# Fewer streamed columns, more tiled square blocks and a rearranged end in a decoder layer

**Profiler page.** One profiled execution on the slowest core, in us unless ns is written; L12 is line 12 of the kernel. 1 busy time (PEld: TensorE's weight loads), 2 busy tenths in 40 slices (PEclk: granted clock), 3 DMA queues, 4 the chain that ended last, 5 costly groups with the idle time before them and its releaser, 6 DMA issues.

```text
span 328.8 us, 9380 instructions; the slowest of 8 cores (323.1 to 328.8 us)
## 1 busy us (share of the span) xinstructions
PE 308.1 (94%) x4024; PEld 271.2 (82%) x4024; DVE 209.1 (64%) x563; ACT 164.8 (50%) x313; POOL 9.5 (3%) x25
## 2 busy tenths in 40 slices
PE   6699999999999999999999999999699999989992
PEld 5679999989999899899999998879677777766760
DVE  6699796769999997537513403401757676666672
ACT  4697999467593769645502120210643333333353
POOL 1000000200005100000000000000000000000000
PEclk9799999999999999999999999999999898899898
DMA  7994033900127999999809999958999999999501
GB/s 161 317 307 164 3 77 106 320 18 11 56 65 234 314 309 224 247 345 341 285 21 289 328 331 346 328 209 262 301 351 328 345 327 306 332 328 343 178 4 32
DMA packets 25028, 75.63 MB, mean 230 GB/s; under 512 B 5096, under 2 KB 7288, under 8 KB 24604
## 3 DMA queue, kind: packets, MB, share of 16 engines
q1 hardware_dynamic: 24668, 74.00, 71.3%
q0 software_dynamic: 320, 1.05, 1.0%
HBM read 73.13 MB, written 0.87 MB: 225 GB/s over the span
## 4 chain that ended last, share of the span: by engine, by line
PE 68%; DVE 12%; DMA 9%; ACT 5%; issue 3%; SPq 2%; DVEq 0%
PE aux L783 15%; PE pj L783 11%; PE pj L633 6%; PE pj L635 5%; PE pj L634 5%; PE pj L627 5%; DMA w_raw<-in 5%; PE pj L629 5%; PE pj L628 5%; DMA x<-in 4%; PE aux L882 1%; DVE states L1696 1%; DVE states L1697 1%; ACT q_all L1274 1%; DVE w_lo L1509 1%
## 5 line engine op out<-in xcount | busy, mean ns | idle before, releaser
L627 PE MATMUL pj<-h_hi,w_hi 128*128 128x260 f32 x128 | 38.1, 298 | 4.3 <-DVE w_lo L1514 3.8
L629 PE MATMUL pj<-h_hi,w_lo 128*128 128x260 f32 x128 | 36.8, 288 | 0.0
L628 PE MATMUL pj<-h_lo,w_hi 128*128 128x260 f32 x128 | 36.7, 287 | 0.0
L1161 ACT ACTIVATE w_hi<-w_raw 128x1024 fp32r<-128x1024 f32 x25 | 26.4, 1055 | 10.1 <-PE pj L629 5.2
L627 PEld LDWEIGHTS pj<-h_hi,w_hi 128*128 128x128 f32 x128 | 24.8, 193 | 6.5 <-DVE w_lo L1514 4.2
L1425 ACT ACTIVATE mt_u<-mt_u 128x3 f32<-128x3 f32 x22 | 4.5, 206 | 47.6 <-DVE mt_u L1952 47.6
L628 PEld LDWEIGHTS pj<-h_lo,w_hi 128*128 128x128 f32 x128 | 24.7, 193 | 0.3 <-issue 0.2
L629 PEld LDWEIGHTS pj<-h_hi,w_lo 128*128 128x128 f32 x128 | 24.8, 193 | 0.0
L1509 DVE TENSOR_TENSOR w_lo<-w_raw,w_hi 128x1024 fp32r<-128x1024 f32 x19 | 23.1, 1217 | 1.1 <-ACT w_hi L1161 0.9
L783 PE MATMUL aux<-h_own,w_raw 128*64 128x68 f32 (+1 forms) x336 | 16.6, 233 | 2.7 <-issue 2.2
L633 PE MATMUL pj<-w_hi,h_hi 128*128 128x256 f32 x64 | 18.4, 288 | 0.0
(11 more groups left out here) (403 smaller groups left out, 856.1 us busy)
## 6 DMA issues: line engine op xcount, KB each, us to landing
w_raw<-in SPq DMA_DIRECT2D x57, 512.0 KB, 10.6
h_under<-in SPq DMA_DIRECT2D x20, 512.0 KB, 11.4
x_under<-in SPq DMA_DIRECT2D x16, 512.0 KB, 11.4
spare<-in SPq DMA_DIRECT2D x10, 512.0 KB, 11.2
k_after<-in SPq DMA_DIRECT2D x8, 512.0 KB, 11.7
v_after<-in SPq DMA_DIRECT2D x8, 512.0 KB, 12.2
cmat<-in SPq DMA_DIRECT2D x6, 512.0 KB, 13.6
x<-in SPq DMA_DIRECT2D x4, 520.0 KB, 9.4
```

The source lines that it names most:

```text
L627: pe.matmul(out, s_hi, m_hi_, start=first, stop=False)
L628: pe.matmul(out, s_hi, m_lo_, start=False, stop=False)
L629: ins = pe.matmul(out, s_lo, m_hi_, start=False, stop=last)
L1161: nc.scalar.activation(w_pair(n)[0], raw(n), ACT.Copy).then_inc(hi_done, 1)
```

**Timings so far.**

- time, median of 3: 331.22 us (329.14 to 343.88)
- time of the profiled execution: 330.9 us
- its span, slowest core (4): 328.8 us
- spans of the 8 cores: 325.0, 323.1, 327.1, 323.8, 328.8, 324.7, 327.1, 327.8 us
- granted TensorE clock, cores 0 to 7: 0.992, 0.993, 0.981, 0.998, 0.967, 0.973, 0.961, 0.955
- TensorE matmul busy: 308.1 us (94%)
- VectorE, ScalarE busy: 209.1 us, 164.8 us
- DMA: 75.63 MB, mean 230 GB/s

**Reference program.**

```python
x = x + mix @ w_out
x = x + _mem_attend(_rmsnorm(x, g_mem_q), mem_k, mem_v, w_mq, w_mo)

def _conv_ffn(h, prev, w_gate, w_up, conv_w, conv_b, w_down):
    gate_in = h @ w_gate
    buf = concatenate([prev, gate_in], axis=1)
    conv = conv_b
    for j in range(3):
        conv = conv + conv_w[j] * buf[:, j:j + t]
    out = (gelu(conv) * (h @ w_up)) @ w_down
    return out, buf[:, -2:]

x = x + f
y = _rmsnorm(x, g_final)
```

**Modification.** Gate blocks multiply columns 0 to 66 and up blocks 2 to 66. Of the square blocks only those with n % 4 == 3 stay at full width. The warm-up has 17 matmuls in place of 8. The residual is put into the accumulators of the final rows in two parts, before the first gate block and behind it. VectorE reads gate and up in two steps, with the low part of a down block between them; ScalarE rounds the last down block earlier; the second half of the final rows is multiplied by its gain while the root is taken, scaled by ScalarE, and stored from ScalarE's queue.

```diff
-WARM = 8
+WARM = 17
...
-            for b in range(2):
-                eng.wait_ge(y_scaled, b + 1)
-                eng.dma_start(y_out[:, 512 * b:512 * (b + 1)], y_rows[:, 512 * b:512 * (b + 1)]).then_inc(stored, 16)
+            eng.wait_ge(y_scaled, 1)
+            eng.dma_start(y_out[:, 0:512], y_rows[:, 0:512]).then_inc(stored, 16)
...
-            def tiled(out, stationary, moving, first, last, strip=STRIP):
+            def tiled(out, stationary, moving, first, last, strip=STRIP, tokens=slice(0, S)):
 
                 for r in range(0, P, strip):
-                    ins = pe.matmul(out[r:r + strip, 0:S], stationary[:, r:r + strip], moving[:, 0:S], start=first,
-                                    stop=last, skip_group_check=True)
+                    ins = pe.matmul(out[r:r + strip, tokens], stationary[:, r:r + strip], moving[:, tokens],
+                                    start=first, stop=last, skip_group_check=True)
...
-                strip = P if N_OUT <= n < N_FF and n % 2 else STRIP
+                strip = P if N_OUT <= n < N_FF and n % 4 == 3 else STRIP
...
             def direct_half(n, out, moving, half, first):
-                strip = P if n % 2 else STRIP
+                strip = P if n % 4 == 3 else STRIP
...
-            def residual_rows():
-
-                pe.wait_ge(x_added, 4)
-                for kt in range(KT):
+            def residual_rows(b):
+
+                pe.wait_ge(x_added, 3 + b)
+                for kt in range(4 * b, 4 * b + 4):
...
+            residual_rows(0)
             for kind, t in FF_ORDER:
...
-                    direct(n, aux[:, t % 4, 0:NW], h_flat, 3 if t == 0 else 0)
+                    direct(n, aux[:, t % 4, 0:NW], h_flat, 3 if t == 0 else 0, slice(0, SMP + 1))
                     if t == 0:
+                        residual_rows(1)
                         pe.wait_ge(own_reduced, 2)
                         column_sums(aux[:, 3, :], own_sums, own_summed)
...
-                    direct(n, pj[:, 2 + t % 2, 0:NW], h_flat)
+                    direct(n, pj[:, 2 + t % 2, 0:NW], h_flat, tokens=slice(HALO, HALO + OUTS))
                 else:
-                    if t == 0:
-                        residual_rows()
                     down(n, t)
...
             for t in range(FT):
                 if t >= 1:
                     high(SPLIT.index(FF_AT["down", t - 1]))
+                if t == FT - 1:
+                    high(SPLIT.index(FF_AT["down", t]))
                 last_tap(t)
                 if t >= 1:
                     open_gate(t - 1)
-            high(SPLIT.index(FF_AT["down", FT - 1]))
...
+            act.wait_ge(y_gained, 1)
+            act.wait_ge(y_root, 1)
+            nc.scalar.activation(y_rows[:, 512:D], g_rows[:, 512:D], ACT.Copy, scale=y_stat[:, 3:4]).then_inc(
+                y_last, 1)
+            act.wait_ge(y_last, 1)
+            act.dma_start(y_out[:, 512:D], y_rows[:, 512:D]).then_inc(stored, 16)
...
             for t in range(FT):
-                read_tile(t)
+                read_gate(t)
                 if t >= 1:
                     low_of_down(t - 1)
+                read_up(t)
+                if t >= 1:
                     multiply(t - 1)
                 first_taps(t)
...
+            dve.wait_ge(g_loaded, 16)
+            dve.wait_ge(y_squared, 1)
+            tt(g_rows[:, 512:D], pj[0:OUTS, 1, :], g_rows[:, 512:D], ALU.mult).then_inc(y_gained, 1)
             dve.wait_ge(y_root, 1)
-            dve.wait_ge(g_loaded, 16)
-            for b in range(2):
-                half = slice(512 * b, 512 * (b + 1))
-                stt(out=y_rows[:, half], in0=pj[0:OUTS, b, :], scalar=y_stat[:, 3:4], in1=g_rows[:, half], op0=ALU.mult,
-                    op1=ALU.mult).then_inc(y_scaled, 1)
+            stt(out=y_rows[:, 0:512], in0=pj[0:OUTS, 0, :], scalar=y_stat[:, 3:4], in1=g_rows[:, 0:512], op0=ALU.mult,
+                op1=ALU.mult).then_inc(y_scaled, 1)
```

More of the change, by code:

```diff
@@ L398, in build @@
         y_scaled = sem("y_scaled")
+        y_squared = sem("y_squared")
+        y_gained = sem("y_gained")
+        y_last = sem("y_last")
         def col(name, i=0, n=1):
@@ L778, in streamed, with direct @@
                 return flat[:, S * kt:S * kt + NW]
-            def tiled(out, stationary, moving, first, last, strip=STRIP):
+            def tiled(out, stationary, moving, first, last, strip=STRIP, tokens=slice(0, S)):
                 for r in range(0, P, strip):
-                    ins = pe.matmul(out[r:r + strip, 0:S], stationary[:, r:r + strip], moving[:, 0:S], start=first,
-                                    stop=last, skip_group_check=True)
+                    ins = pe.matmul(out[r:r + strip, tokens], stationary[:, r:r + strip], moving[:, tokens],
+                                    start=first, stop=last, skip_group_check=True)
                 return ins
-            def direct(n, out, moving, halves_ready=0):
+            def direct(n, out, moving, halves_ready=0, tokens=slice(0, S)):
                 wait_raw(pe, n)
-                strip = P if N_OUT <= n < N_FF and n % 2 else STRIP
+                strip = P if N_OUT <= n < N_FF and n % 4 == 3 else STRIP
                 for kt in range(KT):
@@ L795, in direct @@
                     ins = tiled(out, raw(n)[:, P * kt:P * (kt + 1)], streamed(moving, kt), kt == 0, kt == KT - 1,
-                                strip)
+                                strip, tokens)
                 return ins.then_inc(direct_done, 1)
@@ L1420, in _ @@
             own_inverse_root(aux[:, 3, :], 2)
+            outs = slice(HALO, HALO + OUTS)
             def last_tap(t):
@@ L1427, in last_tap @@
                     act.wait_ge(a_made, t - 1)
-                nc.scalar.activation(conv[:, c, HALO:S], gate[:, c, HALO:S], ACT.Identity, scale=col("conv_w2", t),
+                nc.scalar.activation(conv[:, c, outs], gate[:, c, outs], ACT.Identity, scale=col("conv_w2", t),
                                      bias=col("conv_b", t)).then_inc(tap2_done, 1)
@@ L1449, in _ @@
             act.wait_ge(split_done, len(SPLIT))
-            order.done(nc.scalar.activation(y_square, pj[0:OUTS, 1, :], ACT.Square, accum_out=y_stat[:, 2:3]))
+            nc.scalar.activation(y_square, pj[0:OUTS, 1, :], ACT.Square, accum_out=y_stat[:, 2:3]).then_inc(
+                y_squared, 1)
+            act.wait_ge(y_squared, 1)
             order.done(nc.scalar.activation(y_stat[:, 3:4], y_stat[:, 2:3], ACT.Ln, scale=1.0 / D,
@@ L1944, in _, with read_gate @@
             outs = slice(HALO, HALO + OUTS)
-            def read_tile(t):
+            def read_gate(t):
                 dve.wait_ge(direct_done, DIRECT.index(FF_AT["gate", t]) + 1)
@@ L1951, in read_tile, with read_up @@
                     dve.wait_ge(tap2_done, t - 1)
-                tt(gate[:, t % 2, :], aux[:, t % 4, 0:S], rinv_gate, ALU.mult).then_inc(gate_done, 1)
+                tt(gate[:, t % 2, 0:SMP + 1], aux[:, t % 4, 0:SMP + 1], rinv_gate[:, 0:SMP + 1], ALU.mult).then_inc(gate_done, 1)
+            def read_up(t):
                 dve.wait_ge(direct_done, DIRECT.index(FF_AT["up", t]) + 1)
-                tt(up[:, t % 2, :], pj[:, 2 + t % 2, 0:S], rinv_own[:, :], ALU.mult).then_inc(up_read, 1)
+                tt(up[:, t % 2, outs], pj[:, 2 + t % 2, outs], rinv_own[:, outs], ALU.mult).then_inc(up_read, 1)
             def first_taps(t):
```

**Estimate beforehand.** TensorE was taken to bound the kernel nearly everywhere, the weight stream close behind in the feed-forward stage. Savings of 4.5 to 5.5 + 0.5 + 1.4 + 0.5, about 7.4 us, less some for clock, gave 324.0 us, range 320.5 to 327.8.

**Effect.** Run time went down by 1.3%.

The changed kernel takes 325.48 us (325.09 to 326.33) against 330.25 us for the kernel before, measured beside it, four executions of each. The ratios and times that follow leave out executions that a disturbance of a die lengthened, here the one of the kernel before that took 343.88 us, beside three of 329.14 to 331.22 us. The ratio is 0.987 with a 95% interval of 0.982 to 0.992, 4.3 us less.

The account below looks back on a forecast made before the run.

Parts of the forecast that it names:

- tiling six more square blocks: Two blocks each in output, query and memory-output projections: 6.7 us of TensorE time, 4.5 to 5.5 us reaching the end.
- fewer columns: Gate saves 1 of 68 columns, up 3 of 68: 1.2 us over 22 tiles, about 0.5 left by the stream.
- a shorter end: Kernel's end: splitting the down block before reading up saves some 0.7 us, sharing the two final row scalings 0.7.
- a warm clock: Longer warm-up fills TensorE's idle time before 11 us, so the clock is not 0.50 at 13 us; counted 0.5 us.
- a gain of over 2%: Whole kernel: faster by over 2% had chance 0.55, within 2% 0.42, slower 0.03.
- its premise that the stream limits the feed-forward stage as much as the matmuls do: Feed-forward stage, undisturbed clock: DMA engines about fully busy from 250 us, so stream limits as much as matmuls.
- A tiled block saves 1.12 us: Square blocks in the projections: a full-width block costs 2.07 us, a tiled one 0.95 us, so tiling saves 1.12 us.
- The stream ends 4.5 us earlier, and TensorE waits for blocks: Earlier TensorE closes a DMA hole around memory-output projection; stream ends 4.5 us earlier, not 6.7; TensorE waits longer for blocks.
- The wait of 2.2 us: TensorE's wait in the profile before, taken as a wait for blocks, forecast to grow longer.
- A denser TensorE loses its clock: Denser tiled blocks lower the clock from the projections, longer in feed-forward, with stream end unchanged: 332 us; slower had chance 0.03.

**Why the forecast of 324.0 us was near but too low.**

The forecast was 7 us less than before, by tiling six more square blocks (6.7 us of TensorE time, of which the weight stream was to leave 4.5 to 5.5), fewer columns (0.5), a shorter end (1.4) and a warm clock (0.5). The kernel became 4.3 us faster (a ratio of 0.987; 325.5 us against 329.1 to 331.2 us). The forecast gave a gain of over 2% the larger chance, and it was 1.3%.

The main cause of the outcome: the changed kernel ends with its weight stream, and the stream ends only 2.0 us earlier (last landing at 309.8 us before and 307.8 us after, mean of the cores). On every core of both kernels the last block lands 91.3 to 93.8 us after the memory-output projection began; its transfer takes 17 to 20 us from issue to landing, with the DMA engines fully busy. Behind the landing the kernel before needed 16.1 us (mean; 14.2 to 18.0) and the changed one 13.2 us, on six of eight cores 12.8 to 13.0. So the mean span fell by 4.9 us: 1.3 us by the projection's earlier start, 0.7 us by a shorter stream, 2.9 us because TensorE, which had been behind its stream, caught up with it. There the gain stops. With the loads cut the cores end 25.1 to 27.7 us behind the last landing, and the same change is worth 7.4 us on the median core.

The projection began only 1.3 us earlier (216.9 to 215.6 us), though four of the six blocks stand ahead of it and were to give 4.5 us. Most of the missing 3.2 us are waits of TensorE for its own instructions: 1.8 us per core in the output and query projections, where it had not waited before, and 0.9 us ahead of them, at about 117 us (0.1 us before). Over the whole kernel these waits grew from 3.3 to 8.0 us per core. A block in two strips takes twice the instructions of a full-width block in half the time, and the fetches go beside a weight stream that keeps the DMA engines full; that is the part in the projections. But it is not all: with everything changed except the square blocks the waits are 6.8 us, and from the first gate to the last up block they grew from 3.3 to 5.4 us, though no block there has more instructions. On the four cores of the kernel before whose clock was 0.98 or more in that stage they were 4.5 us already, on the four at 0.89 to 0.92 only 2.1.

That the waits are for instructions rests on their times (65 of 65 end 0.9 to 2.0 us after a fetch of 16,384 bytes ends), on their places (all 65 at 187 or 188 instructions behind a multiple of 256), and on the runs with cut loads, where they fall to 0.9 us in the kernel before and 2.9 us in the changed one. No run changed the number of instructions alone.

The number came near in part by luck. The six blocks, on top of all the rest, are worth 5 us (0.987 with them, 1.002 without), as forecast, but not by the forecast's way: its premise that the stream limits the feed-forward stage as much as the matmuls do was wrong for the kernel before, which ended 1.4 to 5.2 us later behind its last landing than the 12.8 us that the changed kernel needs. This slack made up for a stream that moved 2.0 us and not 4.5. The 2.4 us for columns, end and warm-up brought nothing that the times resolve.

This is where "Runtime: NRT & Kernel Launch" of the Trainium skill, section Instruction fetch mechanics, bears: it says that instructions are refilled in blocks of 16 KiB, 256 instructions, which the packets of 16,384 bytes, their count (32 for 8,276 recorded matmuls and weight loads) and the waits' distance of multiples of 256 instructions agree with. It also says that the cost of crossing a block boundary is mostly hidden; under a full weight stream it was 8.0 us per core here, and the measurement decides.

Point by point:

- **A tiled block saves 1.12 us.** Held. In the kernel with only the square blocks changed, the output and query projections took 24.8 us in place of 27.9, with 1.1 us of waits behind instruction fetches in them; 27.9 - 24.8 + 1.1 = 4.2 us for four blocks, 4.5 forecast. In the whole change they took 25.8 us, with 1.8 us of waits.
- **The stream ends 4.5 us earlier, and TensorE waits for blocks.** This step failed in its size and in its wait; that the stream limits the changed kernel held. The last block landed 2.0 us earlier. TensorE did not wait for blocks in the projections or the gate and up blocks: where it stood idle with no shown releaser, its block had been there for at least 4.0 us. The wait of 2.2 us in the profile before, which I took for one on the stream, was of the same kind; a wait that the profile calls "issue" names no block. It is ScalarE that waits for the stream: in the last 20 to 40 us it takes 2 to 7 of a core's down blocks within 0.1 us of their landing (0 to 3 before), among them the one on which the slowest core's chain of waits hangs, 0.02 us after it.
- **Fewer columns, 0.5 us.** Not resolved: with 68 columns the kernel took 326.3 us, 0.989 against 0.987.
- **The end, 1.4 us.** Half right. Splitting the down block ahead of reading up took 0.6 to 0.8 us off the stretch between the last up block and the last matmul wherever that stretch did not wait for the last loads (6.1 to 5.3 us with cut loads), but in the changed kernel it did, and the stretch stayed at 6.2 us. Sharing the two row scalings gave 0.2 us, not 0.7 (5.7 to 5.5 us from the last matmul): the product with the gain waits for the last square and ends after the root, as the timeline of the slowest core after shows.

```profile
319.39 0.69 DVE L2013 TENSOR_TENSOR q_all<-pj,q_all 65x512 f32<-65x512 f32 x1 [2.80 <-ACT q_all L1455]
319.64 0.20 ACT L1460 ACTIVATE y_stat<-y_stat 65x1 f32<-65x1 f32 x1
320.00 0.74 DVE L2015 SCALAR_TENSOR_TENSOR q_all<-pj,y_stat,q_all 65x512 f32<-65x512 f32 x1
```

- **The longer warm-up, 0.5 us.** Nothing that shows: with 8 warm-up matmuls the changed kernel takes 325.7 us. The longer one keeps the clock from 0.50 at 12 us, but with it TensorE waits some 1.2 us behind an instruction fetch at 117 us on six of eight cores (with 8 on one, 0.6 us), and two of the six then run 6.8 us at a clock of 0.50.
- **A denser TensorE loses its clock.** I had given this as the way to "slower", at 332 us. It is real: with only the square blocks changed, the granted clock fell to 0.81 through the feed-forward stage, that stage took 90.6 us instead of 85.2, and the kernel took 330.7 us, no gain at all. In the whole change it did not happen (0.993 in the mean). Why not is open. Taking out the fewer columns, the new place of the residual rows, or the longer warm-up, one at a time, or the columns and VectorE's order together, left the clock at 0.988 to 0.993 in the mean; with the square blocks and the fewer columns alone 12 of 72 cores were under 0.96, against 32 of 56 with the square blocks alone, but on another chip. None of the parts taken out is needed for it.
- **Not in the forecast: the residual rows.** Moved into the entrance of the feed-forward stage they fill TensorE's waits for VectorE (0.7 and 0.3 us on core 0). With them moved back the kernel took 327.2 us, 0.991 of before against 0.987; the intervals overlap, and the median spans were 320.4 us with them moved back and 321.0 us in the changed kernel. A gain is not shown.

The whole change with only the square blocks left as they were brought nothing (330.9 us, 1.002): on four of its eight cores the clock was at 0.50 at about 120 us, and its output projection began at 173.0 us, 2.0 later than before (medians), which took back more than the shorter end gave (the stretch from the last up block to the last matmul fell from 6.1 to 5.3 us).

**What to carry to other kernels.**

Before making a TensorE stage denser by splitting matmuls into strips, count its instructions as well as its columns, and look at the instruction queue beside the weight stream: idle time that ends at "issue", with the operand long landed, at even steps of a fixed number of instructions, is a fetch and not a load. Then ask whether such waits cost anything: measure on every core the time from the last weight block's landing to the end. Where it is the same on most cores, as here (12.8 to 13.0 us on six of eight), the stream sets the end: what TensorE waits while the stream's last part runs is then free, what it waits ahead of that is not. Two halves of a change can each measure zero and together give the gain, as here (1.002, 1.002 and 0.987); so a part that measures zero alone is not thereby shown to be useless. With eight cores and the slowest as the metric, read the medians of stages over the cores, and then ask separately what made the slowest one slow.

**What the runs showed of the hardware.**

- A fetch of 16,384 bytes on the instruction queue itself takes about 1.0 us (median), with full and with cut loads, and TensorE goes on 1.4 us (median) after its end. Beside a weight stream of some 330 GB/s TensorE waited for it at some of its crossings of 256 instructions, 0.4 to 3.7 us each time. In the gate-to-up stage two fetches ended 6.8 us apart in the mean in both kernels, which only restates the stage's length, and 3.5 us at the least.
- The granted clock has a level of 0.81 beside 1.00 (2.4 GHz) and 0.50 (1.2 GHz), held for 4 us up to 82 us: a tiled up block of 32 matmul records took 1.11 us at it and 0.95 us at 1.00. "TensorE: Matmul & The Clock Gate" of the Trainium skill, section What's actually happening, has the states of 1.2 and 2.4 GHz. The 0.50 stretches agree with it: TensorE fell to 1.2 GHz after it had stood idle, for 3.7 us in the case shown. The same page, section Seeing it yourself, tells of a third state, 13/16 of the clock, to which a peak-current limiter takes a whole die. The level of 0.81 agrees with 13/16. The whole die does not: the cores here went to 0.81 in pairs (0 and 1, 2 and 3, 4 and 5, 6 and 7). With only the square blocks changed, cores 2 and 3 were at 0.81 from 246 us on and cores 0 and 1 of the same die never; the measurement decides. "Advanced Engine Details and Errata" of the Trainium skill, section Clock Domains, says that a power limiter also throttles this clock; no run here measured power or current.
- The 0.81 level came with TensorE busy without a break (60.0 of 60 us on one core, with only the square blocks changed), but a busy TensorE did not always bring it: with the loads cut TensorE was as busy (59.1 of 60 us) at a clock of 1.00.
